# Decoder layer on eight cores: first weight slices cut into pieces, x1's sum, transposes and value copies moved

### Which function is being tuned?

```python
h = rms_norm(x, g_pre_mix[i])
z = h @ w_in[i]
q_r, k_r, v_r, g_r, c_q, c_kv, k_pe = jnp.split(z, splits, axis=-1)
...
mix = jnp.concatenate([y_ret, y_mla], axis=-1) @ w_o[i]
x = x + rms_norm(mix, g_post_mix[i])
h = rms_norm(x, g_pre_ffn[i])
u = causal_depthwise_conv(h @ w_up[i], conv_w[i], conv_b[i])
gate, up = u[..., :D_FF], u[..., D_FF:]
f = (jax.nn.gelu(gate, approximate=True) * up) @ w_down[i]
x = x + rms_norm(f, g_post_ffn[i])
e = (p[i] @ w_ple[i]) * jax.nn.sigmoid(x @ w_ple_gate[i] + b_ple_gate[i])
x = x + rms_norm(e, g_post_ple[i])
```

### What does the change do?

- In the first stage slices 0 and 1 (PIECEWISE = 2) are split in three pieces by ACT and DVE, and TensorE multiplies them piece by piece, each piece as soon as it is split. x's second tile is split behind the first piece of slice 0; the last part of x (slices 4 to 7) is split behind slice 3 for tile 0 and behind slice 4 for tile 1, and its load for tile 1 is issued behind that of slice 4.
- There are 16 products of ones at the start in place of 12.
- slots(t) waits for z_act first, multiplies pieces 1 and 2 of slice 0, then waits for z_dve and multiplies piece 0. identR is made after latents(0) in place of before it.
- The wait before add_mix for all four copies (y_mla) becomes one wait per k block, on y_even and y_odd.
- sum_added for x1 stands in the middle of up 1 (behind 4 of its 8 slices) in place of behind it; turn_x1 moves from between up 0 and up 1 to the end of the feed-forward, in place of the four products of F_WAIT, and into banks 0 and 1. ACT's copies to x1_rows go away: DVE's addition to x2 reads the banks. The transposes of x2 go through banks 4 and 5.

The diff, cut to its core:

```diff
-WARM_UP = 12
-X1_WAIT = 0
-F_WAIT = 4
+WARM_UP = 16
+PIECEWISE = 2
...
+W_HALVES = ((0, KVL // 2), (KVL // 2, KVL))
...
+def split_pieces(k):
+
+    return W_PIECES if k < PIECEWISE else W_HALVES
...
+def pieces_hi(k):
+
+    return sum(len(W_PIECES) if i < PIECEWISE else 1 for i in range(k + 1))
...
+def x1_rows(ps, i):
+
+    return ps[:, i // 2, (i % 2) * COLS:(i % 2 + 1) * COLS]
...
-    first_slots(2)
-    for k in range(4, KD):
+    first_slots(2, (0,))
+    raw(4)
+    first_slots(2, (1,))
+    for k in range(5, KD):
         raw(k)
...
-    split_first(0)
+    split_first(0, 0)
     for k in range(KD):
         split_w(k)
-        if k in (1, 3):
-            split_first((k + 1) // 2)
+        if k == 1:
+            split_first(1, 0)
+            split_first(1, 1)
+        if k == 3:
+            split_first(2, 0)
+        if k == 4:
+            split_first(2, 1)
...
-    act.wait_ge(s.consts_in, 16)
-    act.activation(m.identR, m.ident, ACT.Copy).then_inc(s.mask_ready, 1)
     for t in range(TILES):
         latents(t)
+        if t == 0:
+            act.wait_ge(s.consts_in, 16)
+            act.activation(m.identR, m.ident, ACT.Copy).then_inc(s.mask_ready, 1)
...
-    for c in range(2):
-        act.wait_ge(s.x1_turned, c + 1)
-        act.activation(column_half(m.x1_rows, c), ps[:, 4 + c, :], ACT.Copy).then_inc(s.x1_rows, 1)
     own(act.activation(m.lat_junk[:, 0:1], m.ones[:, 0:1], ACT.Gelu_apprx_tanh))
...
-    dve.wait_ge(s.x1_rows, 2)
     def add_x2(i):
-        dve.scalar_tensor_tensor(column_block(m.x2, i), column_block(m.f_gained, i), m.rstd_row[:, 0:1], column_block(m.x1_rows, i), ALU.mult,
+
+        dve.wait_ge(s.x1_turned, i // 2 + 1)
+        dve.scalar_tensor_tensor(column_block(m.x2, i), column_block(m.f_gained, i), m.rstd_row[:, 0:1], x1_rows(ps, i), ALU.mult,
                                  ALU.add).then_inc(s.x2_ready, 1)
...
+        for t, (xi, wi) in ((0, (0, 0)), (0, (1, 0)), (1, (0, 0)), (0, (0, 1)), (1, (0, 1)), (1, (1, 0))):
+            piece_of(0, t, xi, wi, 0)
+        for k in range(PIECEWISE):
+            for i in range(1 if k == 0 else 0, len(W_PIECES)):
+                for xi in range(2):
+                    for t in range(2):
+                        piece_of(k, t, xi, 0, i)
+            for i in range(1 if k == 0 else 0, len(W_PIECES)):
+                for t in range(2):
+                    piece_of(k, t, 0, 1, i)
+        order = [(k, t, part) for k in range(PIECEWISE, KD - 2) for part in by_w for t in range(2)]
...
         pe.wait_ge(s.x_lo, t - 1)
+        pe.wait_ge(s.z_act, t - 1)
+        for xi, wi in PASSES:
+            pass_of(t, 0, xi, wi, pieces=(1, 2))
         pe.wait_ge(s.z_dve, t - 1)
-        pe.wait_ge(s.z_act, t - 1)
-        for k in range(KD):
+        for xi, wi in PASSES:
+            pass_of(t, 0, xi, wi, pieces=(0,))
+        for k in range(1, KD):
...
-    pe.wait_ge(s.y_mla, PAIRS)
     for b in range(KD):
         for k in range(PAIRS, KD):
+            if b == 0:
+                pe.wait_ge((s.y_even, s.y_odd)[k % 2], (k - PAIRS) // 2 + 1)
             last = add_mix(b, k)
...
-        if (kind, j) == ("up", 0):
-            turn_x1()
-        if (kind, j) == ("up", 1):
-            sum_added(s.x1_added, s.x1_sum)
+            out = ps[:, (0, 1, 6, 7)[j % 4], z * OWN:(z + 1) * OWN]
+            if (kind, j) == ("up", 1):
+                project(U_FF + i, out, m.h_own, lambda: sum_added(s.x1_added, s.x1_sum))
+            else:
+                project(U_FF + i, out, m.h_own)
...
-    keep_warm(F_WAIT, bank=0)
+    turn_x1()
```

More of the change, by code:

```diff
@@ L386, in place @@
     m.x1 = cols("x1", KD)
-    first = taken[0]
-    m.x1_rows = late("x1_rows", D_MODEL)
-    at_start(first)
     m.out = late("out_rows", D_MODEL)
@@ L509, in place @@
     s.x1_turned = sem("x1_turned")
-    s.x1_rows = sem("x1_rows")
     s.row_gains_in = sem("row_gains_in")
@@ L560, in arrivals, with pieces_lo @@
     return u // RING + 1 + (1 if slot < KD or slot >= BASE_SLOTS else 0)
+def split_pieces(k):
+    return W_PIECES if k < PIECEWISE else W_HALVES
+def pieces_hi(k):
+    return sum(len(W_PIECES) if i < PIECEWISE else 1 for i in range(k + 1))
+def pieces_lo(k):
+    return sum(len(split_pieces(i)) for i in range(k + 1))
 def first_features(part):
@@ L613, in raw, with first_slots @@
         sp.dma_start(m.w_in[:, k, :], io.w_kvl[k]).then_inc(s.unit_in[k], 16)
-    def first_slots(part):
+    def first_slots(part, ts=(0, 1)):
         ks = first_features(part)
-        for t in range(2):
+        for t in ts:
             sp.dma_start(m.x_first[t][:, ks, :], io.x_turned[t][:, ks, :]).then_inc(s.x_first_in[t][part], 16)
@@ L1079, in vector_program, with split_w @@
     own = Own(dve, s.dve_own)
-    def split_w(k, half):
-        cols = slice(half * KVL // 2, (half + 1) * KVL // 2)
-        dve.wait_ge(s.w_hi, k + len(W_PIECES))
+    def split_w(k, i):
+        cols = slice(*split_pieces(k)[i])
+        dve.wait_ge(s.w_hi, pieces_hi(k) - (len(W_PIECES) - 1 - i if k < PIECEWISE else 0))
         dve.scalar_tensor_tensor(m.w[1][:, k, cols], m.w_raw[:, k, cols], m.w_in[:, k, 0:1],
@@ L1191, in vector_program @@
     for k in range(KD):
-        for half in range(2):
-            split_w(k, half)
+        for i in range(len(split_pieces(k))):
+            split_w(k, i)
             if k >= FIRST_ANGLES:
-                angle_step(3 * (k - FIRST_ANGLES) + half)
+                angle_step(3 * (k - FIRST_ANGLES) + i)
         if k >= FIRST_ANGLES:
@@ L1527, in parts_of, with pass_of, piece_of @@
         return [(banks[:, i, 0:b - a], a, b) for i, (a, b) in enumerate(W_PIECES)]
-    def pass_of(t, k, xi, wi, in_pieces=False, end=PASSES[-1]):
-        for i, (out, a, b) in enumerate(parts_of(t)):
-            if in_pieces:
-                pe.wait_ge(s.w_hi, i + 1)
+    def pass_of(t, k, xi, wi, end=PASSES[-1], pieces=range(len(W_PIECES))):
+        parts = parts_of(t)
+        for i in pieces:
+            out, a, b = parts[i]
             last = pe.matmul(out, m.x[xi][t][:, k, :], m.w[wi][:, k, a:b], start=(k == 0 and xi + wi == 0), stop=(k == KD - 1 and (xi, wi) == end))
         return last
+    def piece_of(k, t, xi, wi, i):
+        if wi == 0:
+            pe.wait_ge(s.w_hi, pieces_hi(k) - (len(W_PIECES) - 1 - i))
+        else:
+            pe.wait_ge(s.w_lo, pieces_lo(k) - (len(W_PIECES) - 1 - i))
+        if k == 0 and wi == 0 and i == 0:
+            pe.wait_ge((s.x_first_hi, s.x_first_lo)[xi], t + 1)
+        pass_of(t, k, xi, wi, pieces=(i,))
     def first_tiles():
```

50 lines of the change are left out of this document (26 added, 24 removed).

### Where does the old version spend its time?

One profiled execution on the slowest core, in us unless ns is written; L12 is line 12 of the kernel. 1 busy time (PEld: TensorE's weight loads), 2 busy tenths in 40 slices (PEclk: granted clock), 3 DMA queues, 4 the chain that ended last, 5 costly groups with the idle time before them and its releaser, 6 DMA issues.

```text
span 351.3 us, 7374 instructions; the slowest of 8 cores (348.3 to 351.3 us)
## 1 busy us (share of the span) xinstructions
PE 336.6 (96%) x2394; PEld 306.2 (87%) x2394; DVE 216.1 (62%) x476; ACT 157.0 (45%) x328; POOL 67.8 (19%) x105
## 2 busy tenths in 40 slices
PE   6989999999999999999999999989999999999992
PEld 6878889899899999978888986989999999999692
DVE  0689896258233155777458135488877666886884
ACT  3475713424212142854456115455544343554663
POOL 2232566326144080022121100000000000000003
PEclk9899999999999999999999999999999999999998
DMA  6998499432100089990000059998999999996001
GB/s 158 305 323 305 150 339 312 163 119 74 49 2 0 2 247 315 327 371 18 0 3 1 2 177 299 343 352 253 311 325 323 315 313 319 336 305 230 2 1 60
DMA packets 20057, 68.92 MB, mean 196 GB/s; under 512 B 2226, under 2 KB 3634, under 8 KB 20020
## 3 DMA queue, kind: packets, MB, share of 16 engines
q1 hardware_dynamic: 19444, 67.58, 59.1%
q10 hardware_dynamic: 576, 0.87, 0.9%
HBM read 67.92 MB, written 0.52 MB: 195 GB/s over the span
## 4 chain that ended last, share of the span: by engine, by line
PE 81%; DMA 5%; DVE 4%; issue 3%; ACT 3%; SPq 2%; DVEq 0%; POOLq 0%; POOL 0%; ACTq 0%
PE banks L1614 25%; PE banks L1533 22%; PE banks L1901 9%; DMA w_raw<-in_w_kvl 5%; PE banks L1811 4%; PE banks L1800 3%; PE banks L1772 3%; PE banks L1945 3%; PE banks L1784 2%; PE banks L1915 1%; PE banks L1766 1%; PE banks L1590 1%; SPq L613 1%; SPq L619 1%; PE banks L1672 1%
## 5 line engine op out<-in xcount | busy, mean ns | idle before, releaser
L1614 PEld LDWEIGHTS banks<-h_own,unit_slot 128*128 128x128 f32 x832 | 96.8, 191 | 1.7
L1614 PE MATMUL banks<-h_own,unit_slot 128*128 128x130 f32 x832 | 97.6, 275 | 0.0
L1533 PE MATMUL banks<-w_kvl,x_part 128*128 128x336 f32 (+1 forms) x504 | 94.5, 347 | 2.8 <-ACT w_kvl L775 1.6
L1533 PEld LDWEIGHTS banks<-w_kvl,x_part 128*128 128x128 f32 x504 | 84.2, 191 | 11.8 <-issue 3.9
L1025 ACT ACTIVATE conv_acc<-up_normed,gains 128x128 f32<-128x128 f32 x44 | 19.3, 486 | 26.5 <-DVE up_normed L1418 26.3
L1901 PE MATMUL banks<-part,ffn_inner 128*128 128x512 f32 x88 | 27.8, 406 | 1.3 <-DVE part_rows L1422 1.3
L1143 DVE SCALAR_TENSOR_TENSOR rope_products<-banks,rstd_x,rope_cos 128x512 f32<-128x512 f32 x8 | 6.0, 750 | 32.8 <-PE banks L1533 32.4
L1431 DVE SCALAR_TENSOR_TENSOR conv_acc<-up_normed,gains,conv_acc 128x128 f32<-128x128 f32 x88 | 25.0, 347 | 1.4 <-ACT conv_acc L1025 1.4
L806 ACT ACTIVATE lat_raw<-banks,rstd_x 128x160 f32<-128x160 f32 x8 | 3.1, 392 | 49.6 <-PE banks L1533 49.6
L757 POOL TENSOR_TENSOR rstd_row<-total_row,neghalf 128x1 f32<-128x1 f32 x2 | 1.1, 551 | 113.6 <-DVE total_row L1465 113.6
L1084 DVE SCALAR_TENSOR_TENSOR w_kvl<-w_raw,w_kvl 128x592 fp32r<-128x592 f32 x16 | 14.6, 925 | 13.4 <-ACT w_kvl L775 13.4
(11 more groups left out here) (236 smaller groups left out, 554.8 us busy)
## 6 DMA issues: line engine op xcount, KB each, us to landing
unit_slot<-in_units SPq DMA_DIRECT2D x98, 512.0 KB, 7.5
w_raw<-in_w_kvl SPq DMA_DIRECT2D x7, 596.0 KB, 13.5
x_row<-in_x_rows SPq DMA_DIRECT2D x8, 512.0 KB, 7.2
x_raw<-in_x_turned SPq DMA_DIRECT2D x6, 512.0 KB, 5.6
row_gains<-in_row_gains SPq DMA_DIRECT2D x2, 512.0 KB
mask_raw<-in_masks SPq DMA_DIRECT2D x1, 640.0 KB, 6.7
consts<-in_consts SPq DMA_DIRECT2D x1, 582.0 KB, 9.9
x_own<-in_x_own SPq DMA_DIRECT2D x1, 520.0 KB, 8.8
```

The costliest lines, as they stand in the source:

```text
L1533: last = pe.matmul(out, m.x[xi][t][:, k, :], m.w[wi][:, k, a:b], start=(k == 0 and xi + wi == 0), stop=(k == KD - 1 and (xi, wi) == end))
L1614: last = pe.matmul(out, w[:, k, :], acts[:, k, :], start=(k == 0), stop=(k == KD - 1))
```

### What were the times without the change?

| | |
|---|---|
| runs | 352.15, 353.21 and 398.23 us, median 353.21 |
| the profiled execution | 352.86 us; its slowest core (core 3) has a span of 351.3 us, so 1.6 us lie around it |
| spans of cores 0 to 7 | 349.1, 349.6, 348.9, 351.3, 348.3, 350.0, 350.2, 348.7 us |
| busy on core 3 | PE 336.6 us (96%), weight loads 306.2 (87%), DVE 216.1 (62%), ACT 157.0 (45%), POOL 67.8 (19%) |
| the costliest lines | L1614 97.6 us, L1533 94.5 us, L1901 27.8 + 16.2 us |
| DMA | 68.92 MB, mean 196 GB/s |

### What was predicted before the run?

DVE's list behind slice 3's landing was taken to set tile 2, with TensorE's waits and work the later gains. The terms -0.2 - 0.6 - 2.2 = -3.0 us from 352.86 gave 349.9, stated as 350.0, range 348.4 to 352.2.

### What happened to the run time?

New time over old: 0.9886, so faster.

The changed kernel takes 348.47 us (median of 6 runs, 348.18 to 349.44), the kernel before 352.69 (median of 6, 352.15 to 398.23). The ratio is 0.9886, with a 95% interval of 0.9868 to 0.9903: 4.2 us less, which is under 2%.

A forecast was written before the change was run, and what follows sets the result against it.

The forecast's parts named there:

- the likeliest case: Whole kernel: the forecast of 350.0 us comes true, with its own range 349.2 to 351.0; chance 0.72.
- the first rival: First stage: DVE's list loses the 1.03 us POOL takes, tile 2 starts 1.0 us earlier, time 349.0; chance 0.11.
- Two constants and a landing: Each core's time is slice 3's landing plus 20.7 us to tile 2 plus 312.5 us to the end.
- identR, -0.2: Before tile 2: latents(0) moves up 0.20 us with identR behind it, so tile 2 starts at 38.6.
- One wait per k block, -0.6: w_o's attention half: three products fill the 0.67 us idleness; -0.6 us, bounds -0.67 and -0.3.
- turn_x1 and the sum, -2.2, called the limit: Up 1 to down 0: the 1.31 us wait and 0.87 us of transposes go; -2.2 us, bounds -1.8 and -2.2.
- turn_x1 in place of F_WAIT, 0: End of the feed-forward: transposes hide behind the norm's wait, bank reads cost nothing; 0, at most 0.1 us.
- Pieces, order of x, fillers: 0: First slices: TensorE hastens, but slice 3's landing and DVE's later list stay; 0, bounds 0 and -1.03 us.
- The clock did not fall at the end: Rival, 329.5 us to the gate product: only transposes there, so half speed costs 1.7 us, time 351.7; chance 0.10.
- No stretch went slow in the first stage: Rival, slices 1 to 7: TensorE's pauses bring half-speed stretches of 1.7 us each, three giving 354.5; chance 0.04.
- The sum's margin: Rival, up 1: the 0.47 us after DVE's reduction is too small, TensorE stands some tenths, time 350.5.

### Why was the prediction right, and where it was not?

The time, 348.47, is 0.07 us inside the range, and below the likeliest case's own range (349.2 to 351.0). That the range holds it is luck: its lower end, 348.4, was made for the first rival, which did not happen. The gain was 4.2 us where the sum said 3.0. By its steps:

- **Two constants and a landing.** This held, with one exception: on 12 of 64 cores of the old first stage TensorE, and not DVE, set tile 2, on 8 of them visibly late.
- **identR, -0.2.** The kernel with it alone went from 20.7 to 20.45 by the median of seven cores, the rest being as before. Right.
- **One wait per k block, -0.6.** Measured -0.70 alone. The mechanism was right, the size a little small: the step kept 0.07 us for the three new waits, which cost nothing, and its bound of -0.67 is core 3's idleness, where six of the other cores had 0.71.
- **turn_x1 and the sum, -2.2, called the limit.** Measured -2.43 from gate 0 to down 0 in the changed kernel, -0.89 and -1.65 for the parts. The mechanism is as worked out: the sum moved by the half of up 1, the tap follows up_normed, both waits are gone. The term that was mis-sized is the wait: its 1.31 recorded us returned 2.43 - 0.87 = 1.56. The step called TensorE free at 231.86, the recorded end of the last product, and TensorE being free the limit. The stream closes up further than that, by the 0.24 us that the rows after show.
- **turn_x1 in place of F_WAIT, 0.** Right: beyond the pauses, nothing was lost or gained there.
- **Left out of the sum: 0.5 us by DVE's pauses.** Four entries more in DVE's list give -0.25 and -0.33 with no work changed, and the first stage alone the same. The changed kernel shows this as the -0.14 at uv and the -0.34 between down 0 and the gate product's end. No step of the prediction had a place for it, because it took a list that is unchanged in its work as unchanged in its time.
- **Pieces, order of x, fillers: 0.** Right within a tenth as to the usual core (20.83 alone, 20.72 before). It was taken from the cores of one execution, in which none was late. The time is that of the slowest of eight, and there a lateness on one core in eight can count. The pieces left no core beyond 21.1 us of 16; what that gave in time is not shown by a timed comparison.

From tile 2 to the end the parts make -0.7 - 2.4 - 0.5 = -3.6, as measured (-3.5 to -3.6). The distance from slice 3's split fell by 0.16 by the medians (20.72 to 20.56), identR's gain less what the pieces cost. That is 3.8 of the 4.2 us; the last 0.4 may be the landing of slice 3 or the late cores, and stays unassigned.

The rivals: the first stage did not follow (20.36 to 20.60 us, not 19.5). The clock did not fall at the end; the window from 326 to 332 us with its transposes has 1.00. The Trainium skill ("TensorE: Matmul & The Clock Gate", Part 4) says that transposes don't count as work for the clock in the same way. With eight and then four of them this trace doesn't show it, and no run here has a longer stretch. No stretch went slow in the first stage, though TensorE waits there more often (five short waits, 1.9 us, on core 7; two, 2.7 us, on core 3 before). The clock did fall so in the attempt with five angle steps in a row, behind a single wait of 2.38 us. The sum's margin was enough: 0.50 us, by the trace, where the prediction had 0.47.

### What carries over to other kernels?

A wait that is removed from a stream of short products can give back more than the idleness on record (1.56 for 1.31 us here, 0.70 for 0.71 at another place), so the recorded figure is no upper bound. On a program of several cores, look at every core of several executions before calling a step's lateness hidden: the time is that of the worst one. And where an engine's long list covers a handover, one step moved into a gap that is really free gives more than three moved into one that isn't.

### What did the runs show that was not expected?

DVE pauses for up to 0.38 us at fixed entries of its instruction list, here always 59 to 61 more than a multiple of 128, whatever stands there; at some of these entries no pause shows. Waits that are already satisfied, put where DVE is idle, cost nothing that could be measured, but they shift the work against these pauses: four of them made this kernel 0.57 us faster from tile 2 to the end (312.55 to 311.98), and 64 gave back 0.35 of it at down 0. Differences of this size between two kernels need this ruled out first.
